# 160 tokens instead of 128 take their value rows by gathers in a two-layer expert network

**Profile.** One profiled execution on the slowest core, in us unless ns is written; L12 is line 12 of the kernel. 1 busy time (PEld: TensorE's weight loads), 2 busy tenths in 40 slices (PEclk: granted clock), 3 DMA queues, 4 the chain that ended last, 5 costly groups with the idle time before them and its releaser, 6 DMA issues.

```text
span 3935.9 us, 60526 instructions
## 1 busy us (share of the span) xinstructions
PE 3843.4 (98%) x18901; PEld 3304.5 (84%) x18901; DVE 2832.6 (72%) x5565; ACT 1902.5 (48%) x3593; POOL 1745.8 (44%) x1769
## 2 busy tenths in 40 slices
PE   8998999999999899999999999999999999999998
PEld 6665888888888899999788888888888887999997
DVE  3747799778732588886777773998777623888876
ACT  3746433577743333334555553333877633333334
POOL 0311345778720588841200001446877602788711
PEclk9999999999999999999999999999999999999999
DMA  8557566555556699993588873334555655999972
GB/s 268 168 154 184 163 200 205 196 194 190 187 213 205 224 370 372 370 369 123 158 239 240 236 213 113 115 119 154 201 190 187 235 194 173 334 366 363 374 254 91
DMA packets 547145, 875.96 MB, mean 223 GB/s; under 512 B 40576, under 2 KB 384768, under 8 KB 543136
## 3 DMA queue, kind: packets, MB, share of 16 engines
q1 hardware_dynamic: 458544, 605.81, 47.2%
q0 software_dynamic: 51568, 201.04, 13.9%
q10 hardware_dynamic: 36864, 67.13, 4.6%
HBM read 745.57 MB, written 262.21 MB: 256 GB/s over the span
## 4 chain that ended last, share of the span: by engine, by line
PE 72%; POOL 14%; issue 6%; DVE 3%; ACT 3%; DMA 1%; ACTq 0%; another core or an unknown queue 0%; DVEq 0%; POOLq 0%
PE ps L188 64%; POOL own_act L1546 6%; POOL own_rows L1556 6%; PE ps L1706 2%; ACT first_scaled L1725 1%; POOL w_lo L174 1%; PE ps L2243 1%; PE ps L2222 1%; DMA own_rows<-value_rows,own_row_at 1%; ACT w_hi L161 1%; PE ps L1208 1%; PE ps L2013 1%; DVE w_lo L167 1%; PE ps L929 0%; PE ps L570 0%
## 5 line engine op out<-in xcount | busy, mean ns | idle before, releaser
L188 PE MATMUL ps<-h_hi,w_hi 128*128 128x512 f32 (+1 forms) x3072 | 1157.9, 377 | 32.5 <-DVE w_lo L167 12.9
L167 DVE TENSOR_TENSOR w_lo<-w_raw,w_hi 128x1024 fp32r<-128x1024 f32 x584 | 718.2, 1230 | 631.4 <-ACT w_hi L161 595.5
L188 PE MATMUL ps<-h_hi,w_lo 128*128 128x512 f32 (+1 forms) x3072 | 1143.9, 372 | 1.4 <-issue 1.4
L188 PE MATMUL ps<-h_lo,w_hi 128*128 128x512 f32 (+1 forms) x3072 | 1143.0, 372 | 0.6 <-issue 0.6
L161 ACT ACTIVATE w_hi<-w_raw 128x1024 fp32r<-128x1024 f32 x693 | 733.1, 1058 | 801.0 <-PE ps L188 599.5
L188 PE MATMUL ps<-y_hi,w_hi 128*128 128x512 f32 (+1 forms) x2368 | 873.2, 369 | 17.7 <-DVE w_lo L167 13.2
L188 PE MATMUL ps<-y_hi,w_lo 128*128 128x512 f32 (+1 forms) x2368 | 869.1, 367 | 1.2 <-issue 1.2
L188 PE MATMUL ps<-y_lo,w_hi 128*128 128x512 f32 (+1 forms) x2368 | 868.4, 367 | 1.1 <-issue 0.9
L188 PEld LDWEIGHTS ps<-h_hi,w_hi 128*128 128x128 f32 x3072 | 578.5, 188 | 128.5 <-issue 23.0
L188 PEld LDWEIGHTS ps<-h_hi,w_lo 128*128 128x128 f32 x3072 | 578.2, 188 | 83.5 <-issue 1.5
L188 PEld LDWEIGHTS ps<-h_lo,w_hi 128*128 128x128 f32 x3072 | 578.6, 188 | 80.0 <-issue 3.9
(11 more groups left out here) (359 smaller groups left out, 3613.4 us busy)
## 6 DMA issues: line engine op xcount, KB each, us to landing
value_rows<-in_v SPq DMA_DIRECT2D x256, 512.0 KB, 6.0
w_raw<-in_u SPq DMA_DIRECT2D x256, 512.0 KB
w_raw<-in_v SPq DMA_DIRECT2D x256, 512.0 KB
acts<-gelu ACTq DMA_DIRECT2D x256, 256.0 KB, 2.2
gates<-gate_group POOLq DMA_DIRECT2D x28, 2048.0 KB, 8.0
gelu_block<-acts SPq DMA_DIRECT2D x256, 192.0 KB
gate_block<-gates SPq DMA_DIRECT2D x96, 512.0 KB
w_raw<-in_od_in SPq DMA_DIRECT2D x65, 512.0 KB
```

What stands on the lines that cost most here:

```text
L167: self.nc.vector.tensor_tensor(self.wl[:, slot % SPL, :], self.raw[:, slot, :], self.wh[:, slot % SPL, :].bitcast(F32), ALU.subtract).then ...
L188: ins = self.nc.tensor.matmul(out, a[:, s, w], b[:, k, :], start=first and j == 0 and m == 0, stop=last and j == n - 1 and m == 2)
```

**Old kernel.**

- median of 3 runs: 3934.22 us (3932.24 to 3934.82)
- the profiled execution: 3937.54 us, span 3935.9 us
- TensorE (PE) busy: 3843.4 us, 98% of the span
- VectorE (DVE) busy: 2832.6 us, 72%
- ScalarE (ACT) busy: 1902.5 us, 48%
- GpSimd (POOL) busy: 1745.8 us, 44%
- data moved by DMA: 875.96 MB, mean 223 GB/s
- chain that ended last: PE 72%, POOL 14%, issue 6%, DVE 3%, ACT 3%

**Computes.**

```python
def peer(h, w_q, sub_k1, sub_k2, u, v):
    b, s, d = h.shape
    q = jnp.einsum('bsd,dhk->bshk', h, w_q)
    ...
    top_s, pos = lax.top_k(cand_s, PEER_TOPK)
    idx = jnp.take_along_axis(cand_i, pos, axis=-1)
    gate = jax.nn.softmax(top_s.astype(F32), axis=-1).astype(h.dtype)
    ...
    def expert_block(args):
        hx, ix, gx = args
        act = jax.nn.gelu(jnp.einsum('tkd,td->tk', u[ix], hx), approximate=False) * gx
        return jnp.einsum('tk,tkd->td', act, v[ix])

    return lax.map(expert_block, (hb, ib, gb)).reshape(b, s, d)

def reference(x, p, ...):
    for i in range(DEPTH):
        j = i // 2
        h = rmsnorm(x, norm_mix[i])
        ...
        x = x + peer(rmsnorm(x, norm_ffn[i]), pk_w_q[i], pk_sub_k1[i], pk_sub_k2[i], pk_u[i], pk_v[i])
        gate = jax.nn.sigmoid(rmsnorm(x, norm_ple[i]) @ ple_gate[i])
        x = x + gate * (p[i] @ ple_w[i])
    return rmsnorm(x, norm_final)
```

**Modification.** The dense part shrinks from 384 to 352 tokens; the gates are still made for 384 (`GT`). The 32 further tokens have their 128 experts spread over the 128 partitions, four groups of 32, so that 32 more gathers serve them: a layer has 160 row gathers and 160 activation gathers, not 128 of each. Twelve additions, not ten, come in a block, from unit 5 of block 0 on. In the last block a product with `quad` adds the four groups up. VectorE's multiplication by the gate and its low half now handle four units in one operation, in two steps each, and ScalarE's high halves move accordingly (`HI_AT`); the first block is prepared over the last eight units of the stage before it, not four. Twelve activation gathers run ahead, not 24.

```diff
-DT = T - P
+GT = T - P
+EXTRA = 32
+DT = GT - EXTRA
 NTD = DT // TG
+NGD = GT // TG
...
+            nc.gpsimd.memset(p.quad[:, :], 0.0).then_inc(const.sem, 1)
             nc.gpsimd.memset(p.ident[:, :], 0.0).then_inc(const.sem, 1)
-            pool.wait_ge(const.sem, 1)
+            for g in range(P // EXTRA):
+                pool.wait_ge(const.sem, 2 + g)
+                nc.gpsimd.affine_select(out=p.quad[:, :], in_=p.quad[:, :], compare_op=ALU.not_equal,
+                                        fill=1.0, base=-g * EXTRA, pattern=[[-1, EXTRA]], channel_multiplier=1
...
+        for n in range(2):
+            mine = slice((last - n) * S, (last - n + 1) * S)
+            link(v.scalar_tensor_tensor(out=expert[:, n, :], in0=key[:, 0, mine], scalar=float(KEYS),
+                                        in1=key[:, 1, mine], op0=ALU.mult, op1=ALU.add))
+            link(v.scalar_tensor_tensor(out=place[:, n, :], in0=expert[:, n, :], scalar=float(T),
+                                        in1=p.token[:, n:n + 1].to_broadcast([P, S]), op0=ALU.mult, op1=ALU.add))
+        v.tensor_copy(own.gate[:, 0:S], key[:, 2, last * S:(last + 1) * S])
+        v.tensor_copy(own.row_at[:, 0:S], expert[:, 0, :])
+        v.tensor_copy(own.act_at[:, 0:S], place[:, 0, :])
+        for g in range(P // EXTRA):
+            to, of = slice(g * EXTRA, (g + 1) * EXTRA), slice(P - EXTRA, P)
+            some, base = slice(g * own.KB, (g + 1) * own.KB), (last - 1) * S
+            v.tensor_copy(own.gate[to, S:own.K], key[of, 2, base + g * own.KB:base + (g + 1) * own.KB])
+            v.tensor_copy(own.row_at[to, S:own.K], expert[of, 1, some])
+            ins = v.tensor_copy(own.act_at[to, S:own.K], place[of, 1, some])
+        link(ins)
...
-    K = PEER_HEADS * SEL
-    GROUP = 16
+    KA = PEER_HEADS * SEL
+    KB = KA * EXTRA // P
+    K = KA + KB
+    GROUP = 8
     RING = 4
-    LEAD = 24
-    FIRST = 1
-    TURNS = (1, 1, 1, 2, 1, 1, 1, 2)
+    LEAD = 12
+    FIRST = 5
+    TURNS = (1, 2, 1, 2, 1, 2, 1, 2)
...
-    AHEAD = 4
     FETCH_AT = 12
     PIECES = 3
+    QUAD = 4
+    CUTS = (0, NTD // 3, 2 * NTD // 3, NTD)
+    HI_AT = (0, 1, 3, 4, 6, 7, 8, 8, 8)
...
+        n = i * BLOCK + j
+        first = sum(self.TURNS[m % BLOCK] for m in range(self.FIRST, n))
+        return range(min(first, self.K), min(first + self.TURNS[j], self.K)) if n >= self.FIRST else ()
...
+        total = self.sum[:, k // self.KA, :]
+        if k % self.KA == 0:
+            ins = v.tensor_scalar(total, self.ring[:, r, :], self.act[:, k:k + 1], None, ALU.mult)
         else:
             dve.wait_ge(self.used.sem, self.used.at(k))
-            ins = v.scalar_tensor_tensor(out=self.sum[:, :], in0=self.ring[:, r, :], scalar=self.act[:, k:k + 1],
-                                         in1=self.sum[:, :], op0=ALU.mult, op1=ALU.add)
+            ins = v.scalar_tensor_tensor(out=total, in0=self.ring[:, r, :], scalar=self.act[:, k:k + 1],
+                                         in1=total, op0=ALU.mult, op1=ALU.add)
...
-        per = own.LEAD // B
+        for k in range(own.LEAD):
+            own.load_act(pool, k)
         for i in range(NBLOCK):
-            s = i % 2
             for j in range(B):
-                if i == 0:
-                    for k in range(j * per, j * per + per):
-                        own.load_act(pool, k)
                 for k in own.turns(i, j):
                     own.load_act(pool, k + own.LEAD)
                     own.load_row(pool, k + own.RING)
...
+    def his(self, act, i, s, j):
+        for k in range(*self.HI_AT[j:j + 2]):
+            self.hi(act, i, s, k)
+
     def mult(self, dve, i, s, j):
 
+        n = self.QUAD
         if j == 0:
             dve.wait_ge(self.bl[s].sem, self.bl[s].at(self.PER * (i // 2 + 1)))
-        a3 = self.at[:, s, j, 0:DT].rearrange("p (g t) -> p g t", g=NTD)
-        self.p.nc.vector.tensor_tensor(a3, a3, self.gt[:, s, :, j * TG:(j + 1) * TG], ALU.mult
-                                       ).then_inc(self.gt_.sem, 1)
+        a4 = self.at[:, s, j:j + n, :].rearrange("p n (g t) -> p n g t", g=NTD)
+        g4 = self.gt[:, s, :, j * TG:(j + n) * TG].rearrange("p g (n t) -> p n g t", n=n)
+        self.p.nc.vector.tensor_tensor(a4, a4, g4, ALU.mult).then_inc(self.gt_.sem, n)
 
     def lo(self, dve, i, s, j):
-        dve.wait_ge(self.ah.sem, i * BLOCK + self.ah.base + j + 1)
-        self.p.nc.vector.tensor_tensor(self.dense[s][1][:, j, :], self.at[:, s, j, 0:DT],
-                                       self.dense[s][0][:, j, :].bitcast(F32), ALU.subtract
-                                       ).then_inc(self.al.sem, 1)
-
-    def early(self, k):
-
-        per = BLOCK // self.AHEAD
-        first = (k - (self.TAIL - self.AHEAD)) * per
-        return range(first, first + per) if first >= 0 else ()
+        n = self.QUAD
+        dve.wait_ge(self.ah.sem, i * BLOCK + self.ah.base + j + n)
+        self.p.nc.vector.tensor_tensor(self.dense[s][1][:, j:j + n, :], self.at[:, s, j:j + n, :],
+                                       self.dense[s][0][:, j:j + n, :].bitcast(F32), ALU.subtract
+                                       ).then_inc(self.al.sem, n)
+
+    def make(self, dve, i, s, j):
+
+        n = self.QUAD
+        if j % 2 == 0:
+            if j < BLOCK // 2:
+                self.mult(dve, i, s, j * n // 2)
+            else:
+                self.lo(dve, i, s, (j - BLOCK // 2) * n // 2)
...
-                    ins = p.nc.tensor.transpose(p.ps[:, j, DT:T], own.sum[:, j * P:(j + 1) * P], p.ident[:, :])
+                    w = slice(j * P, (j + 1) * P)
+                    p.nc.tensor.transpose(p.ps[:, j, GT:T], own.sum[:, 0, w], p.ident[:, :])
+                    ins = p.nc.tensor.matmul(p.ps[:, j, DT:GT], own.sum[:, 1, w], p.quad[:, :], start=True, stop=True)
...
-            for j in self.early(k):
-                self.hi(act, 0, 0, j)
+            if k >= self.TAIL - BLOCK:
+                self.his(act, 0, 0, k - self.TAIL + BLOCK)
...
-                    self.hi(act, i + 1, 1 - s, j)
+                    self.his(act, i + 1, 1 - s, j)
...
-                self.mult(dve, 0, 0, j)
-                if j:
-                    self.lo(dve, 0, 0, j - 1)
+            if k >= self.TAIL - BLOCK:
+                self.make(dve, 0, 0, k - self.TAIL + BLOCK)
         for i in range(NBLOCK):
             s = i % 2
             for j in range(B):
-                if j == 0:
-                    self.lo(dve, i, s, B - 1)
                 p.split_lo(dve, i * B + u0 + j + 1, (u0 + j + 1) % RAW)
                 if i < NBLOCK - 1:
-                    self.mult(dve, i + 1, 1 - s, j)
-                    if j:
-                        self.lo(dve, i + 1, 1 - s, j - 1)
+                    self.make(dve, i + 1, 1 - s, j)
```

More of the change, by code:

```diff
@@ L130, in __init__ @@
         self.spare = sb("spare", [P, 1])
-        self.token = sb("token", [P, 1])
+        self.token = sb("token", [P, 2])
+        self.quad = sb("quad", [P, EXTRA])
         self.ps = ctx.enter_context(nc.psum_tensor("ps", [P, 8, 512], F32))
@@ L267, in _ @@
                            allow_small_or_imprecise_dtypes=True)
-            nc.gpsimd.iota(p.token[:, :], pattern=[[0, 1]], base=DT, channel_multiplier=1,
+            nc.gpsimd.iota(p.token[:, :], pattern=[[-P, 2]], base=GT, channel_multiplier=1,
                            allow_small_or_imprecise_dtypes=True)
+            nc.gpsimd.memset(p.quad[:, :], 0.0).then_inc(const.sem, 1)
             nc.gpsimd.memset(p.ident[:, :], 0.0).then_inc(const.sem, 1)
-            pool.wait_ge(const.sem, 1)
+            for g in range(P // EXTRA):
+                pool.wait_ge(const.sem, 2 + g)
+                nc.gpsimd.affine_select(out=p.quad[:, :], in_=p.quad[:, :], compare_op=ALU.not_equal,
+                                        fill=1.0, base=-g * EXTRA, pattern=[[-1, EXTRA]], channel_multiplier=1
+                                        ).then_inc(const.sem, 1)
+            pool.wait_ge(const.sem, 2 + P // EXTRA)
             nc.gpsimd.affine_select(out=p.ident[:, :], in_=p.ident[:, :], compare_op=ALU.not_equal,
@@ L277, in _ @@
                                     fill=0.0, base=-1, pattern=[[-1, P]], channel_multiplier=1)
-    const.base += 1
+    const.base += 2 + P // EXTRA
     ld.base += 16
@@ L1408, in __init__ @@
         self.gx = p.sb("gate_terms", [P, NS], ctx=ctx)
-        self.gr = p.sb("gate_rounded", [P, DT], F32R, ctx=ctx)
-        self.expert = p.sb("own_expert", [P, 2, self.S], ctx=ctx)
+        self.gr = p.sb("gate_rounded", [P, GT], F32R, ctx=ctx)
+        self.expert = p.sb("own_expert", [P, 4, self.S], ctx=ctx)
         self.u0 = p.unit
@@ L1431, in tensor @@
         for k in range(3):
-            for t in range(DT // P):
+            for t in range(GT // P):
                 ins = p.nc.tensor.transpose(p.ps[:, 2 + k, t * P:(t + 1) * P],
@@ L1491, in vector @@
         dve.sem_inc(self.dr.sem, 1)
[L1492 to L1497, removed]
@@ L1498, in vector @@
```

(89 more changed lines are left out.)

2 lines of the change are left out of this document (removed).

**Predicted.** Gathers on GpSimd, beside nearly full DMA engines, were to bound a block at 37 us: 41 us lost a layer, some 20 back, 42 us in all, giving 3975 us, 80% between 3895 and 4050.

**Effect.** The edit cost 2.8% of the run time.

The changed kernel takes 4048.11 us (median of 4 runs, 4025.76 to 4060.44), the one before 3933.77 us. The ratio is 1.0285, with a 95% interval from 1.0239 to 1.033: 114 us slower by the medians.

What follows compares the result with a forecast made beforehand.

Steps and rivals of the forecast that it cites:

- TensorE as the limit: Value stage: narrower products cut a block from 33.4 to 30.8 us, 81 us in all, if TensorE stays the limit; not expected.
- The DMA engines' bytes: Value stage while gathers run: a block moves 13.4 MB instead of 12.6, at 375 GB/s 35.7 us.
- GpSimd's time a block: Value stage: 3.4 us a gather pair, 41 us for twelve, taken as 37 us because part is waiting for crowded DMA.
- The base: Value stage before the change: TensorE's 33.4 us a block, so 445 us for the 13.3 blocks that now take 493.
- The stop at the stage's start: Value stage's start: earlier, longer first-block preparation gives back part of the stop; with overlapping stalls some 20 us a layer.
- the overlap of stalls: Value stage: the gathers' stalls partly overlap, counted with the start's gain as some 20 us back a layer.
- The narrower products behind the last gathers: End of the value stage: the other 2.7 blocks, without row gathers, save 7 us a layer.
- The strongest way to the other side: Value stage: full queue causes stalls, DMA holds 390 GB/s, 34 us a block, start stop vanishes; near 3900 us; faster: chance 0.25.
- The four-unit operations: VectorE in the value stage: four wider operations of some 1.6 us, about 32 us a block in all, no worse.

**Why the prediction was right in direction and wrong in size.**

The forecast was 3975 us, 41 us slower; measured were 114 us more by the medians, 88 between the profiled executions.

**Main cause.** The change puts 12 pairs of gathers in a block of eight units where there were ten, and 160 pairs in a layer where there were 128, and the number of gathers sets the pace of the stage. A pair (one gather of a value row, one of an activation) took 3.42 us before and 3.29 after, so a block went from 34.2 to 39.5 us, while TensorE, left alone, needs 31.0. Two runs show that it is the number: with seven of eight activation gathers left out, and the row bytes untouched, the kernel took 3883.0 us, and with seven of eight row gathers left out and all activation gathers kept 3824.4 us, against 4048.1. Halving the bytes of every row and keeping the number changed nothing (4049.4 us). The chains of waits from 1400 to 1700 us, before and after, run through the gathers on GpSimd (POOL) in both kernels:
```profile
by line: POOL own_rows L1556 32.4%; POOL own_act L1546 31.8%; issue 14.7%; PE ps L188 14.1%; DMA own_rows<-value_rows,own_row_at 5.4%; DVE own_sum L1574 1.3%; DVE w_lo L167 0.8%; ACT w_hi L161 0.4%; DVE gelu_block L1843 0.2%; DVE h_lo L1848
```
```profile
by line: POOL own_rows L1577 35.1%; POOL own_act L1567 35.0%; issue 16.7%; DMA own_rows<-value_rows,own_row_at 10.1%; DVE own_sum L1596 3.1%; DVE blocks L1872 0.5%; DVEq L1595 0.1%; DVE w_lo L171 0.1%; DVE own_act L1588 0.1%
```
The gathers already led the chain of the steady stretch before the change, level with TensorE, which was busy 266.5 of 270 us; two more pairs a block put them well above it.

**TensorE as the limit: rightly rejected.** The prediction gave 160.6 ns for a product of 352 columns, by the slope between 384 and 512, and 81 us of gain if TensorE stayed the limit, and expected that it would not. Measured were 161.4 ns at a granted clock of 1.00, with most row gathers left out. With 128 gathered tokens, the four-unit operations, and only the dense part narrowed from 384 to 352 tokens, the time did not move (3939.3 against 3936.8 us). What fills its block, 35.6 us for ten pairs, is not GpSimd's time alone: GpSimd waited there for VectorE's additions 45.6 of 300 us and ScalarE for weight loads 49.8.

**The DMA engines' bytes: a limit that did not bind.** The prediction put 13.4 MB a block at 375 GB/s, 35.7 us, beside GpSimd's time. Halving the gathered bytes changed nothing (4049.4 us, pair 3.31 us, DMA share from 0.96 to 0.77). The DMA engines set the pace only once seven of eight activation gathers were gone, and then they held 396 GB/s, 33.9 us a block.

**GpSimd's time a block: the step that failed.** The rows gave 3.4 us a pair, 41 us for twelve, and the prediction cut this to 37 us because "part of that is waiting for the crowded DMA". It is not. A gather's time over its shortest, 0.94 us, stayed with half the bytes (1.32 us on the mean, 1.34 in the changed kernel, from 1410 to 1680 us). It vanished when no VectorE operation had two SBUF operands: every gather then took 0.93 to 0.95 us, also in a run with few activation gathers whose DMA engines were fuller than the changed kernel's (394 GB/s, not 340). Measured were 39.5 us a block (the mean gather fell from 1.40 to 1.36 us in that stretch); 2.5 us over 13.3 blocks and two layers are 66 us that the forecast left out. Keeping the 41 us that the rows gave, with no discount, would have given some 4082 us, 34 above the time.

**The base was off the other way, the start about right.** The forecast counted 33.4 us for a block before, TensorE's time; the pairs took 34.2, 11 us a layer less loss. The stop at the stage's start was to give back 20 us a layer, for that and the overlap of stalls; the stretch before the first ring gather is 29.3 us shorter in the first stage, of which the three units that the gathers begin earlier explain 3 x 3.9 = 12, so 18 (13 in the second). The narrower products behind the last gathers were to save 7 us a layer. The stretch there is 9.5 us shorter, but it also begins 0.2 of a block later, some 7 us, so no row measures that term. With the paces of the first stage the forecast's sum becomes 42 + 66 - 22 = 86 us, beside 88 between the profiled executions. In part that is chance, as the second stage had other paces (3.44 us a pair before, 3.23 after). The rest to the medians' 114 us is that the changed kernel's profiled execution is its fastest.

**The strongest way to the other side** supposed that a gather's stalls come from a full queue and that the DMA engines could hold 390 GB/s, 34 us a block. The second half is true once activation gathers are few: 396 GB/s, 33.9 us a block, 3883.0 us. The first is false: at 394 GB/s, with one-operand operations on VectorE, a gather took 0.94 us.

**The four-unit operations.** The forecast saw no harm in them. Alone, with the new start, they gave 3936.8 against 3936.4 us (ratio 0.9995 [0.9981, 1.0008]), and steady blocks of 35.0 instead of 34.2 us: what the start gives, the blocks take. That the longer operations hold a gather up longer (2.37 us at most in the changed kernel, 1.99 before) is not the reason: the mean gather of that run was shorter, 1.22 us against 1.40, and GpSimd waited 47.0 of 300 us for additions. The reason for its longer blocks stays open.

**What stays open.** Freeing the gathers of VectorE's hold (only operations with one SBUF operand on VectorE) did not make the kernel faster: 4114.9 us with full rows, 4120.2 with half rows. Weights then landed late, ScalarE waiting up to 10.4 and 11.6 us for one load, though the DMA engines were at 0.90 and 0.71 of their time. It is not the reductions that stood in for VectorE's work (with one activation gather in eight they cost 4 us), not the bytes, and not the activation gathers alone. In all the kernels with one activation gather to every row, eight with those of before and after, a pair took 3.2 to 3.6 us, whatever paced GpSimd. In the changed kernel GpSimd's own stream fills the time (its idle time is issue, 0.30 us a gather, but for 12.6 us); what bounds the pair when it does not is not settled. So it is shown that the number of gathers costs the time, and that their time on GpSimd is the longest chain in the changed kernel; it is not shown that a shorter gather would give the time back.

**What to carry to other kernels.**

Count the gathers that GpSimd issues before counting their bytes: work moved from a dense product to gathers was paid by the gather here, 1.65 us each in the changed kernel, and halving their size gave nothing. An engine whose groups show only its issue time as idle is at its limit, even at 82% busy, and its measured time a piece should go into the sum without a discount until a trace shows what the excess is. A saving on the engine that looks full is worth nothing while another chain fills the same block: narrowing TensorE's products by 8% moved the time by less than 0.3%. And an engine at its limit may hide a second limit just below: with only one-operand operations on VectorE every gather was at its shortest, and the kernel was slower, not faster.

**What the runs showed of the hardware.**

- A gather's time on GpSimd depends on what VectorE is doing. In the changed kernel, from 1350 to 1790 us, 45 gathers began while VectorE ran no operation longer than 0.5 us: 0.95 us at most. The 221 that began during one took 1.43 us on the mean, up to 2.37, and 188 of them ended 0.75 to 1.0 us behind that operation's end. The Trainium skill, SBUF — State Buffer, section "Who interferes with whom", says that a VectorE instruction with two inputs in SBUF contends with a GpSimd instruction that reads SBUF, and that one with at most one such input, outside the two-port modes, does not. The runs agree (a gather here takes its row numbers from a tile in SBUF): with one-operand reductions in their place every activation gather took 0.94 us (minimum 0.940, maximum 0.953), also while VectorE was busy. Here is the hold in the changed kernel, GpSimd and then VectorE:
```profile
1502.47 1.14 POOL L1577 DMA_INDIRECT own_rows<-value_rows,own_row_at  x1 [0.30 <-issue]
1503.91 2.37 POOL L1567 DMA_INDIRECT own_act<-acts,own_act_at  x1 [0.31 <-issue]
```
```profile
1503.84 1.62 DVE L1877 TENSOR_TENSOR y_lo<-blocks,y_hi 128x1408 fp32r<-128x1408 f32 x1
```
The gather began 0.07 us after the 1408-element subtraction and ended 0.82 us after its end.
- Taking the hold away did not make the kernel faster: without it the kernel was 67 us slower (4114.9 against 4048.1).
- The DMA engines hold 396 GB/s for 270 us when the small gathers are few, and 340 GB/s in the changed kernel.
- The granted clock of TensorE was 1.00 over the steady stretch before and 0.95 after, where it stops several times a block; with seven of eight row gathers out, where it never stops, it was 1.00 again. In the run without two-operand operations one stretch of three units behind a stop of 4 us took 198 ns a product instead of 161, with granted clocks of 0.72, 0.50 and 0.92 in the three stretches of 2 us that follow the stop. 0.50 is the lower of the clock's two levels, 1.2 GHz.
